# Attention scores of block 1 that wait for their own query unit, with the wait for the values at the first product

**Profiler page.** How to read it: one execution, slowest core, us unless ns; L and a number is a source line. 1 busy time by engine, 2 the same in 40 slices (tenths; PEclk the granted TensorE clock), 3 DMA queues, 4 the chain that set the end, 5 groups by cost and what they waited for, 6 DMA issues and landing times.

```text
span 2710.6 us, 48367 instructions
## 1 busy us (share of the span) xinstructions
PE 2658.5 (98%) x21628; PEld 2621.0 (97%) x21628; DVE 1607.5 (59%) x1667; ACT 1192.0 (44%) x1339; POOL 227.6 (8%) x241
## 2 busy tenths in 40 slices
PE   6999999999999999999999999999999999999997
PEld 6999999999999999999999999999999999999997
DVE  6545566444455666899654444556666654566654
ACT  3444344444443444554544344334444443444442
POOL 3600021001100010271000000000000000000000
PEclk8999999999999999999999999999999999999999
DMA  6566444445455766546454545556555556555553
GB/s 209 185 203 201 152 151 157 156 140 168 144 171 175 237 195 202 180 161 202 148 172 154 171 151 185 178 182 200 189 187 187 187 172 191 176 179 185 183 185 115
DMA packets 466814, 479.03 MB, mean 177 GB/s; under 512 B 7984, under 2 KB 464304, under 8 KB 466480
## 3 DMA queue, kind: packets, MB, share of 16 engines
q1 hardware_dynamic: 459312, 464.01, 53.4%
q10 hardware_dynamic: 6272, 8.79, 1.0%
q0 software_dynamic: 1024, 3.15, 0.4%
HBM read 471.72 MB, written 4.19 MB: 176 GB/s over the span
## 4 chain that ended last, share of the span: by engine, by line
PE 93%; DVE 6%; ACT 1%; DMA 0%; issue 0%; DVEq 0%; SPq 0%; ACTq 0%
PE bank L550 29%; PE bank L551 29%; PE bank L552 29%; DVE conv_y L1563 2%; DVE w_lo L1248 2%; DVE sq L1431 1%; PE bank L667 0%; PE bank L698 0%; PE bank L721 0%; DMA x<-x 0%; PE bank L633 0%; PE bank L634 0%; PE bank L665 0%; PE bank L757 0%; PE bank L733 0%; PE bank L666 0%
## 5 line engine op out<-in xcount | busy, mean ns | idle before, releaser
L1248 DVE TENSOR_TENSOR w_lo<-w_raw,w_hi 128x2048 fp32r<-128x2048 f32 (+1 forms) x442 | 1002.2, 2269 | 719.4 <-ACT w_hi L790 717.2
L790 ACT ACTIVATE w_hi<-w_raw 128x2048 fp32r<-128x2048 f32 (+3 forms) x445 | 833.7, 1880 | 517.2 <-PE bank L552 502.6
L550 PE MATMUL bank<-h_hi,w_hi 128*128 128x256 f32 x1552 | 444.3, 286 | 15.0 <-DVE h_lo L1252 15.0
L551 PE MATMUL bank<-h_lo,w_hi 128*128 128x256 f32 x1552 | 440.5, 284 | 0.0
L552 PE MATMUL bank<-h_hi,w_lo 128*128 128x256 f32 x1552 | 440.4, 284 | 0.0
L550 PE MATMUL bank<-xn_hi,w_hi 128*128 128x256 f32 x1408 | 404.2, 287 | 5.5 <-DVE w_lo L1248 5.5
L551 PE MATMUL bank<-xn_lo,w_hi 128*128 128x256 f32 x1408 | 400.7, 285 | 0.0
L552 PE MATMUL bank<-xn_hi,w_lo 128*128 128x256 f32 x1408 | 400.5, 284 | 0.0
L550 PE MATMUL bank<-hn_hi,w_hi 128*128 128x256 f32 x1408 | 398.6, 283 | 0.0
L552 PE MATMUL bank<-hn_hi,w_lo 128*128 128x256 f32 x1408 | 398.5, 283 | 0.0
L551 PE MATMUL bank<-hn_lo,w_hi 128*128 128x256 f32 x1408 | 398.5, 283 | 0.0
(11 more groups left out here) (354 smaller groups left out, 4891.3 us busy)
## 6 DMA issues: line engine op xcount, KB each, us to landing
w_raw<-w_in SPq DMA_DIRECT2D x168, 1024.0 KB, 5.1
w_raw<-w_up SPq DMA_DIRECT2D x88, 1024.0 KB, 5.1
w_raw<-w_merge SPq DMA_DIRECT2D x32, 1024.0 KB, 5.5
w_raw<-w_down SPq DMA_DIRECT2D x32, 1024.0 KB, 5.4
w_raw<-w_nsa_out SPq DMA_DIRECT2D x16, 1024.0 KB, 5.4
w_raw<-w_out SPq DMA_DIRECT2D x16, 1024.0 KB, 5.4
w_raw<-w_mem_kv SPq DMA_DIRECT2D x16, 1024.0 KB, 5.4
w_raw<-w_o SPq DMA_DIRECT2D x16, 1024.0 KB, 6.2
```

The costliest lines, as they stand in the source:

```text
L550: e.matmul(dst, a, b, start=first, stop=True, skip_group_check=True)
L551: e.matmul(dst, a, d, start=False, stop=True, skip_group_check=True)
L790: e.activation(hi, src, ACT.Copy).then_inc(S["w_hi"], 1)
L1248: e.tensor_tensor(lo, src, hi.bitcast(F32), ALU.subtract).then_inc(S["w_lo"], 1)
```

**Starting point.**

| what | value |
|---|---|
| time, median of 3 runs | 2711.8 us (2710.56 to 2712.86) |
| profiled execution | 2712.44 us, span 2710.6 us |
| TensorE matmuls (PE) | 2658.5 us busy, 98% |
| VectorE (DVE) | 1607.5 us busy, 59% |
| ScalarE (ACT) | 1192.0 us busy, 44% |
| DMA | 479.03 MB, mean 177 GB/s |
| the chain that ended last | PE 93%, DVE 6%, ACT 1% |

**Computes.**

```python
proj = h @ w_in[layer]
(u_pool, g_pool, q, kc_raw, vc_raw, k_sel, v_sel, k_win, v_win, g_nsa, g_br) = jnp.split(proj, split_at, axis=-1)
qh = rope(heads(q, N_Q_HEADS), pos)...
ksh = rope(heads(k_sel, N_KV_HEADS), pos)
kwh = rope(heads(k_win, N_KV_HEADS), pos)
...
sc = jnp.einsum("bqhgd,bnhd->bhgqn", qb, kc) * scale        # and the same with the keys of ksh and of kwh
p = softmax(masked sc)
o = jnp.einsum("bhgqn,bnhe->bqhge", p, v)                   # and the same with v_sel and v_win
```

**Change tried.** A score of head hd waits on rope_dve for 3 * (4 + hd // 2 + 1), from 15 for heads 0 and 1 to 36 for heads 14 and 15, instead of always for 36. The wait for the four value units goes from every score to the first product of head 0. Instructions and their order stay.

```diff
@@ -625,8 +625,7 @@
             def h1_score(hd):
                 kv = hd // (HEADS // KV_HEADS)
                 q0_, q1_ = q1[:, hd, 0:P], q1[:, hd, P:T]
-                e.wait_ge(S["rope_dve"], 36)
-                e.wait_ge(S["v_tok"], 4)
+                e.wait_ge(S["rope_dve"], 3 * (4 + hd // 2 + 1))
                 e.wait_ge(S["kc_dve"], 4)
                 if hd:
                     e.wait_ge(S["h1_mask"], 4 * hd - 2)
@@ -662,6 +661,8 @@
                 e.wait_ge(S["h1_pt_dve"], hd + 1)
                 if hd:
                     e.wait_ge(S["h1_out"], hd)
+                else:
+                    e.wait_ge(S["v_tok"], 4)
                 e.matmul(OB[:, 0:T], v_sel[:, 0, c], pt[:, 0:256], start=True, stop=False, skip_group_check=True)
```

**Effect.** The kernel needs nearly the same time, 0.16% less.

| what | before | after |
|---|---|---|
| median of 20 runs | 2711.82 us (2710.08 to 2714.14) | 2708.0 us (2704.98 to 2709.52) |
| ratio, 95% interval | | 0.9984 (0.9978 to 0.999) |
| profiled execution | 2712.44 us, span 2710.6 | 2709.52 us, span 2707.7 |
| TensorE matmuls busy | 2658.5 us | 2655.8 us |
| mean granted clock | 0.991 | 0.992 |

The kernel became faster by 3.8 us, 0.14% by the medians; the ratio's interval spans 2.7 to 6.0 us. The profiled execution of after is the slowest of its 20 runs, so its end has to be read with care.

A forecast was written before the change was run, and what follows sets the result against it. TensorE was taken as the limit where the change acts. Saving 4.84 us at the gap plus 0.44 from three slow matmuls, together 5.3 us, gave 2706.5 us, range 2704.4 to 2708.6.

The forecast's parts named there:

- The sum of the gap: From the last tile's end to the next tile's first matmul: 6.50 us before, 1.66 after, saving 4.84 us.
- The clock as a second cost: In the 3.6 us after the gap the clock is 0.57; head 0's scores take 3.21 us, head 1's 1.66.
- three slow matmuls: The next weight matmuls after head 0's scores take 0.40, 0.21 and 0.19 us instead of 0.12 each, giving back 0.44.
- I see no wait that takes it back: Behind the rotation, weight splits come early enough and later work moves with TensorE, so the 5.3 us saving stays.
- The rival: TensorE catches up with weight splits behind the rotation, idles at low clock; about 2713 us, not faster; no separate chance given.
- the one gap of size: From 280 us on TensorE is busy nearly always, except 3.31 us before head 0's scores, awaiting the rotation's last add.

**Why the prediction held, and where it was loose.**

**The main cause.** Before the change TensorE stood still for 3.31 us ahead of head 0's scores, waiting for the rotation of the last query unit, which head 0 doesn't read; the scores that followed ran at a low clock. With the wait set to the head's own query unit, the piece from the end of the last projection tile to the next tile's first matmul shrank from 6.50 us to 1.66. The kernel went from 2711.82 to 2708.0 us, ratio 0.9984 (0.9978 to 0.999). With the rotation wait alone changed it took 2707.03 us against 2712.44 for before beside it, so the moved wait for the values has no part that shows.

**The sum of the gap: right.** The prediction took 4.84 us for this piece, reading the cost of scores without a gap from head 1, 1.66 us. After the change head 0's scores take just that, and the saving is 6.50 - 1.66 = 4.84 us.

**The clock as a second cost: right, slightly large at the end.** The granted clock in 300.4 to 304 us rose from 0.57 to 1.00, that is, from near 1.2 GHz to 2.4 GHz. With the gap filled by matmuls of constants and the wait left in place, the clock stayed at 1.00 and head 0's scores took 1.78 us instead of 3.21, though they began just as late. The prediction added 0.44 us for three slow matmuls, as if each took 0.12 us at the full clock. The first matmul behind the scores takes 0.21 us there even so, after the change as behind head 1's scores before it, which leaves 0.35 us of the term. From the next tile's first matmul to the first one of the pooling output the time fell from 146.55 us (450.2 - 303.65) to 146.26 (444.8 - 298.54), 0.3 us.

**"I see no wait that takes it back": right close behind the change, loose later.** The prediction checked the tiles behind the rotation, and the lead was 5.4 us at the pooling output and 5.5 us at block 2's input. Of this 5.1 us are the change's, as TensorE was 0.27 us ahead before the scores began. With the rotation wait alone changed it wasn't ahead, and its lead at the pooling output was 5.2 us, against the 5.3 forecast. The rival, in which TensorE catches up with the weight splits behind the rotation and the low clock returns there, didn't happen: after the change TensorE was busy without a break from 280 to 440 us, at a clock of 1.00. But it also said that all later work moves with TensorE, and in the profiled execution of after 2.6 us of the lead were lost in block 2's convolution: TensorE waited 8.9 us for weight parts there and not 5.5. That is nearly all of the difference between the 5.3 us forecast and the 2.9 us of the profiled pair. The prediction left that stage unread, though VectorE is busy there without a break (20.00 of 20.00 us in each stretch from 1140 to 1220 of before). It called the gap ahead of head 0 the one gap of size from 280 us on, which holds to 440 us only: later come one of 2.83 us before the attention output's product, four waits of 5.5 us together in the convolution, and one of 3.2 us behind it.

**Is that loss a price of the change?** The runs speak against it, but don't prove it. With the rotation wait alone changed the same stage took 280.1 us, against 280.4 before and 283.0 with the full change. With GpSimd's tap additions cut to 16 columns it took 269.4 us with the old wait and with the new, and the medians of that pair are 5.55 us apart (2700.36 and 2694.81 us). So the closed gap is worth about what was forecast at the place where it acts, 5.1 to 5.2 us by the start of the pooling output. Two later stages then differ from one profiled execution to another: the convolution by 2.9 us, between two kernels that have the same gap closed, and the stretch from the attention output's product to block 2's input by 1.5 us, 279.3 or 277.8, as the clock falls behind the 2.83 us gap or holds. What can't be settled, with one profile of each kernel, is whether the mean of these stages shifts with the earlier start. The clock held behind that gap in two of three profiles with the new wait and in none of three with the old. The medians give 3.8 us for the full change and 5.4 for the rotation wait alone, and the intervals of their ratios overlap almost wholly. A part of the shortfall of 1.5 us at the median (5.3 forecast, 3.8 measured) thus has no cause that is shown.

**The range and the chances.** 2708.0 us lies in the forecast range of 2704.4 to 2708.6, in its upper part. The forecast put slightly more than half on a gain within 0.2% and slightly less on one beyond it; 0.16% by the ratio, 0.14% by the medians, is within.

**What to carry to other kernels.**

A wait for the last count of a producer, where the consumer reads only an early part, can cost TensorE the whole tail of that producer, once, at the first consumer; add to the idle time what the matmuls behind it lose at the lower clock, by comparing the first consumer with the second. Then read every later stage in which TensorE waits for another engine before calling the gain safe. When a change is worth some microseconds and one profiled execution shows less, compare when the same matmul starts in both traces, at several points, and begin with one ahead of the change: this tells the gain from a head start and from what another stage drew in that execution.

**What the runs showed of the hardware.**

- VectorE's instructions take longer beside GpSimd's additions, by steps. Six taps of 128x256 take 2.46 us alone and up to 5.38 beside the additions, a weight split 2.28 or 2.83, and the longest tap goes from 971 ns to 486 when the additions are cut to 16 columns. With that cut block 2's convolution stage took 269.4 us and not 280.4, and TensorE's waits for weight parts in it, 5.5 us without the cut, were gone. In two kernels that both have the new rotation wait and differ only in where the wait for the values stands the stage took 280.1 and 283.0 us. The Trainium skill, "SBUF — State Buffer", section "SBUF: two separate sides", says that the port pair which VectorE and GpSimd share is an exclusive lock and not a division of bandwidth. By the same section a VectorE instruction with two inputs in SBUF and a GpSimd one that reads SBUF contend for it, and the first to start holds it for its whole instruction while the other waits. The doubled taps agree with it, as taps and splits have two such inputs; the runs here changed the size of the additions only and don't show the lock itself.
- Nearly the same idle gap can bring the low clock or not. Behind a gap of 2.83 us before the attention output's first matmul the clock fell in four of six profiled executions and held in two. With the full change it was 0.83 in a 10 us stretch, with 55 matmuls; with the rotation wait alone it was 1.00, with 65. From that matmul to block 2's input it was 279.3 us in each of the four and 277.8 in each of the two, so this moves an execution by 1.5 us. Behind the 3.31 us gap before head 0's scores the clock had fallen in both profiled executions that had it (0.57 and 0.53 in 300.4 to 304 us).
- Matmuls of constants into a bank that isn't in use held the clock at 1.00 through a wait of the same length: eight of 128x256 in float32 took 3.6 us, and the six score steps behind them 1.78 us, against 3.21 and 3.39 behind an idle gap.
